# Output projection of the first token tile by head pairs inside the two later attentions

**Trace summary.** The page is one execution under the profiler, slowest core; times in us unless marked ns, Lnnn a source line. Parts: engine busy times, 40 slices in busy tenths (PEclk is TensorE's granted clock), DMA queues, the critical chain, the costliest instruction groups (busy, mean ns, idle before and its releaser), DMA issues. The chain is left out here.

```text
span 2387.5 us, 24600 instructions
## 1 busy us (share of the span) xinstructions
PE 1903.9 (80%) x9143; PEld 1022.9 (43%) x9143; DVE 1350.7 (57%) x3261; ACT 327.3 (14%) x812; POOL 554.9 (23%) x567
## 2 busy tenths in 40 slices
PE   6998766666678699988877777798999988777776
PEld 4665433333365464444323222384654444323322
DVE  2633110000057658767777876556487688778865
ACT  1052000000021420010100000113301100000000
POOL 1000000000000115434434343100134444344432
PEclk9999888878889899999999999999999999999999
DMA  9987999999988359999999999894499999999997
GB/s 388 411 250 314 432 428 429 428 429 429 396 302 347 109 219 399 421 421 422 409 422 420 421 400 421 355 360 175 169 401 421 422 421 418 420 419 413 412 422 298
DMA packets 146903, 894.78 MB, mean 375 GB/s; under 512 B 18428, under 2 KB 30556, under 8 KB 63580
## 3 DMA queue, kind: packets, MB, share of 16 engines
q0 software_dynamic: 73728, 536.90, 54.4%
q1 hardware_dynamic: 73052, 356.25, 37.5%
HBM read 889.68 MB, written 3.42 MB: 374 GB/s over the span
## 5 line engine op out<-in xcount | busy, mean ns | idle before, releaser
L1662 PE MATMUL psum<-sb_area 128*128 128x512 f32 x2048 | 983.8, 618 | 234.4 <-DVE sb_area L2262 230.9
L2280 DVE CUSTOM_DVE_ANT_0 sb_area<-sb_area 128x1024 f32<-128x1024 f32 x512 | 626.0, 1224 | 272.2 <-DMA sb_area<-in_peer_uv,sb_peer_e 269.4
L761 POOL DMA_INDIRECT sb_area<-in_peer_uv,sb_peer_e x512 | 537.3, 1049 | 1028.3 <-PE psum L1662 733.1
L1662 PEld LDWEIGHTS psum<-sb_area 128*128 128x128 f32 x2048 | 377.1, 194 | 720.7 <-DVE sb_area L2262 372.3
L1358 PE MATMUL psum<-sb_area 128*32 128x256 f32 x2048 | 171.6, 508 | 132.5 <-DMA sb_area<-in_moe_w_gu 130.5
L1897 DVE COPY sb_area<-psum 128x128 f32<-128x128 f32 x32 | 9.3, 292 | 393.1 <-PE psum L1370 393.1
L1076 ACT ACTIVATE sb_small<-sb_small 128x2 f32<-128x2 f32 x256 | 52.1, 203 | 1153.6 <-DVE sb_small L2280 1153.6
L2262 DVE SCALAR_TENSOR_TENSOR sb_area<-sb_ident,sb_small,sb_area 128x128 f32<-128x128 f32 x512 | 156.5, 346 | 54.9 <-ACT sb_small L1076 50.4
L1358 PEld LDWEIGHTS psum<-sb_area 128*32 128x32 f32 x2048 | 82.6, 144 | 220.8 <-DMA sb_area<-in_moe_w_gu 144.5
L1131 PE MATMUL psum<-sb_area 128*128 128x256 f32 x784 | 172.9, 382 | 3.5 <-DVE sb_area L1734 3.2
L743 POOL TENSOR_SCALAR_AFFINE_SELECT sb_area<-sb_area 128x256 f32<-128x256 f32 x1 | 0.4, 408 | 749.9 <-DVE sb_area L2090 749.9
(11 more groups left out here) (299 smaller groups left out, 1381.3 us busy)
## 6 DMA issues: line engine op xcount, KB each, us to landing
sb_area<-in_moe_w_gu SPq DMA_DIRECT2D x30, 4096.0 KB, 33.3
sb_area<-in_ada_w SPq DMA_DIRECT2D x72, 1024.0 KB, 12.9
sb_area<-in_moe_w_dn SPq DMA_DIRECT2D x32, 2048.0 KB, 24.0
sb_area<-in_peer_w_q SPq DMA_DIRECT2D x8, 2048.0 KB
sb_area<-in_sb_w_in SPq DMA_DIRECT2D x6, 2048.0 KB
sb_area<-in_odd_w_in SPq DMA_DIRECT2D x6, 2048.0 KB
sb_area<-in_even_w_in SPq DMA_DIRECT2D x5, 2048.0 KB
sb_area<-in_moe_w_gu SPq DMA_DIRECT2D x4, 2048.0 KB, 21.3
```

Of the source, the lines that this page charges most:

```text
L761: pool.indirect_dma_start(uv_rows[s], None, rows, bass.IndirectOffsetOnAxis(ap=peer_e[:, m:m + 1], axis=0)).then_inc(named(f"uv_loaded{s}" ...
L1662: last = pe.matmul(ps[:, 4 + 2 * t + half, :], diag[:, s, :], uv_rows[s][:, D + half * HALF:D + (half + 1) * HALF], start=(k == 0), stop=( ...
L2280: dve.tensor_tensor_reduce(uv_rows[s][:, 0:D], uv_rows[s][:, 0:D], h_tok[:, m // P, :], 1.0, 0.0, ALU.mult, ALU.add, dots[:, m % BODY:m % ...
```

**Starting point.**

| | us |
|---|---|
| time, median of 3 runs | 2389.01 (2386.35 to 2390.53) |
| the profiled execution, span | 2387.5 |
| PE busy | 1903.9 (80%) |
| DVE busy | 1350.7 (57%) |
| ACT busy | 327.3 (14%) |
| all matmuls of the output projections (three stages), PE busy | 84.2, 192 instructions of 593 ns |
| gathers of expert rows in the chain that ended last | 8% of the span |

**Reference program.**

```python
def second_block(x, c, ...):
    c_act = jax.nn.silu(c)
    for layer in range(DEPTH_2):                      # 2 layers: even, odd
        mod = (c_act @ ada_w[layer] + ada_b[layer])[:, None, :]
        sh1, sc1, g1, sh2, sc2, g2 = jnp.split(mod, 6, axis=-1)
        h = rmsnorm(x, norm_mix[layer]) * (1.0 + sc1) + sh1
        y = even_mixer(h, ...) if layer % 2 == 0 else odd_mixer(h, ...)
        x = x + g1 * y                                # g1 is the "conditioned row" of the mixer
        h = rmsnorm(x, norm_ffn[layer]) * (1.0 + sc2) + sh2
        x = x + g2 * peer_ffn(h, ...)
    return rmsnorm(x, norm_final)

def even_mixer(h, ...):                               # 8 heads of 64, then 4 differential heads of 128
    o_a = dsa_attention(...)
    o_b = diff_attention(...)                         # ends: rmsnorm(o, subln_g) * (1.0 - lam_init)
    return jnp.concatenate([o_a, o_b], axis=-1) @ w_out

def odd_mixer(h, w_in, b_forget, w_out):              # 16 heads of 64
    o = forgetting_attention(...)
    return o @ w_out

def peer_ffn(h, w_q, sub_keys, u, v):                 # per token: find 128 of 16384 experts, gather their rows
    q = (ht @ w_q).reshape(T, PEER_HEADS, 2, PEER_QDIM // 2)
    ...
```

**Patch.**

- The products of token tile 0 with the output weights, both halves, are issued pair by pair inside the attention. Odd layer: from iteration 4 on, block i-4 after the values of pair i-3; the last block after the attention. Even layer: block 4 ahead of and blocks 5, 6 after the values of iteration 9, block 0 ahead of and blocks 7, 1, 2 after those of iteration 10, block 3 after the attention. The half that would collide with the attention's banks goes to PSUM bank 7.
- The conditioned row is made before the even attention and in iteration 1 of the odd one.
- The norm of the differential heads is exp(-0.5 ln(mean + eps)) on ScalarE, one pipeline stage earlier, with a table that holds both functions loaded ahead; the spreading product and the scaling move into iteration 8.
- `project_out` keeps its old order for the first stack; the products of tile 1 stay behind (`project_second`).

```diff
--- before.py
+++ after.py
@@ -119,6 +119,7 @@
         var = sb("var", [P, NT])
         std = sb("std", [P, NT])
         rstd = sb("rstd", [P, NT])
+        eps = sb("eps", [P, 1])
         small = sb("small", [P, 256])
         rel_near = sb("rel_near", [P, T])
         rel_far = sb("rel_far", [P, P])
@@ -513,6 +514,11 @@
             n = groups_of(stage)[-2][0]
             return 2 * (n % 2), 2 - 2 * (n % 2)
 
+        def out_bank(n, t):
+
+            late = n in (groups_of("even")[-1][0], groups_of("odd")[-2][0])
+            return 7 if late and t == 0 else 2 * (n % 2) + t
+
         def turned_bank(stage, t, half):
 
             if stage not in TILED:
@@ -712,6 +718,7 @@
                                     base=0, pattern=[[-1, P]], channel_multiplier=1))
             pool.sem_inc(ident_made, 1)
             step(pool.memset(ones[:, :], 1.0))
+            step(pool.memset(eps[:, :], EPS))
             step(pool.memset(neg_ones[:, :], -1.0))
             step(pool.memset(zeros[:, :], 0.0))
             step(pool.memset(causal_add[:, :], 0.0))
@@ -963,6 +970,8 @@
                 for i in range(PAIRS_OF + 3):
                     if i < PAIRS_OF:
                         exps(i)
+                    if stage == "odd" and i == 1:
+                        take_row("odd", 2)
                     if 2 <= i < PAIRS_OF + 2:
                         take_turned(i - 2)
                     if stage == "even" and i == PAIRS_OF - 1:
@@ -972,9 +981,10 @@
                         act.wait_ge(named("latent_dve"), SUBLN)
                         act.activation(oT[:, 4:8, :].rearrange("p h t -> p (h t)"), ps[:, 2:4, :].rearrange("p b n -> p (b n)"),
                                        ACT.Copy, scale=subln_col[:, 0:1]).then_inc(named("diff_act"), 1)
-                    if stage == "even" and i == PAIRS_OF + 1:
-                        act.wait_ge(named("diff_dve"), 1)
-                        act.activation(diff_std, diff_std, ACT.Sqrt).then_inc(named("diff_act"), 1)
+                    if stage == "even" and i == PAIRS_OF:
+                        act.wait_ge(named("diff_pe"), 1)
+                        step(act.activation(diff_std, ps[:, 7, 0:T], ACT.Ln, bias=eps[:, 0:1], scale=0.5 / HEAD))
+                        act.activation(diff_std, diff_std, ACT.Exp, scale=-0.5).then_inc(named("diff_act"), 1)
                     if i >= 3 and not is_diff(stage, order[i - 3]):
                         take_pair(i - 3)
 
@@ -989,6 +999,7 @@
             act.activation(kv_std, kv_std, ACT.Sqrt).then_inc(named("latent_act"), 1)
             take(*even[1])
             take(*even[2])
+            act.preload_act_table_set("natural_log_exp_and_others")
             act.wait_ge(named("latent_dve"), LAM_SUM)
             act.activation(lam_exp, lam_sum, ACT.Exp).then_inc(named("latent_act"), 1)
 
@@ -1005,10 +1016,10 @@
                 take(*even[3 + i])
             for n, g in even[7:9]:
                 take(n, g)
+            take_row("even", 2)
             act.wait_ge(ada_sums, 7)
             softmax_attention("even")
 
-            take_row("even", 0)
             def peer(stage):
                 L = layer_of(stage)
                 groups_here = groups_of(stage)
@@ -1106,7 +1117,6 @@
             for n, g in groups_of("odd"):
                 take(n, g)
             softmax_attention("odd")
-            take_row("odd", 2)
             peer("peer1")
             roots("all")
 
@@ -1159,14 +1169,14 @@
                                             ident[:, :])
                     last.then_inc(xt_done, 1)
 
-            def out_products(n, g, t, ks):
+            def out_products(n, g, t, ks, first=0, final=KC - 1):
 
                 for k in ks:
-                    last = pe.matmul(ps[:, 2 * (n % 2) + t, :], oT[:, k, t * P:(t + 1) * P], wring[n % 3][:, k, :],
-                                     start=(k == 0), stop=(k == KC - 1), skip_group_check=True)
+                    last = pe.matmul(ps[:, out_bank(n, t), :], oT[:, k, t * P:(t + 1) * P], wring[n % 3][:, k, :],
+                                     start=(k == first), stop=(k == final), skip_group_check=True)
                 return last
 
-            def project_out(stage, row_too):
+            def project_out(stage):
 
                 (na, ga), (nb, gb) = groups_of(OUT_OF[stage])[-2:]
                 pe.wait_ge(w_loaded[na % 3], w_turns(na))
@@ -1174,12 +1184,26 @@
                 out_products(na, ga, 0, range(KC)).then_inc(named("out_begun"), 1)
                 pe.wait_ge(w_loaded[nb % 3], w_turns(nb))
                 pe.wait_ge(proj_out, nb - 1)
-                if row_too:
-                    pe.wait_ge(row_loaded, 16 * ROW_TURN[OUT_OF[stage]])
                 out_products(nb, gb, 0, range(KC)).then_inc(named("out_begun"), 1)
+                project_second(stage)
+
+            def project_second(stage):
+
+                na, ga = groups_of(OUT_OF[stage])[-2]
                 out_products(na, ga, 1, range(5))
                 transpose_tile(stage, 0)
                 out_products(na, ga, 1, range(5, KC)).then_inc(proj_done, 1)
+
+            def project_first(stage, ks):
+
+                order = PAIR_ORDER[stage]
+                for k in ks:
+                    for n, g in groups_of(stage)[-2:]:
+                        if k == order[0]:
+                            pe.wait_ge(w_loaded[n % 3], w_turns(n))
+                        last = out_products(n, g, 0, (k,), order[0], order[-1])
+                        if k == order[-1]:
+                            last.then_inc(named("out_begun"), 1)
 
             def transpose_norm(stage):
 
@@ -1328,7 +1352,7 @@
                     stick_values(i - 2)
             make_row("mix1", 4)
             pe.wait_ge(av_out, PAIRS_OF)
-            project_out("moe", False)
+            project_out("moe")
             out_products(*groups_of("mix1")[-1], 1, range(KC)).then_inc(proj_done, 1)
             def moe_pass(p):
                 def dispatch(j, h):
@@ -1502,14 +1526,38 @@
                         scores(i)
                     if 2 <= i < PAIRS_OF + 2:
                         turn(i - 2)
-                    if stage == "even" and i == PAIRS_OF:
+                    if stage == "odd" and i == 1:
+                        make_row("odd", 2)
+                    if stage == "even" and i == 3:
+                        pe.wait_ge(row_loaded, 16 * ROW_TURN["even"])
+                    if stage == "even" and i == PAIRS_OF - 1:
                         pe.wait_ge(named("diff_act"), 1)
                         for h in range(DIFF_HEADS):
                             last = pe.matmul(ps[32 * h:32 * (h + 1), 7, 0:T], ones[:, 0:32], diff_sq[:, h, :], start=True, stop=True,
                                              skip_group_check=True)
                         last.then_inc(named("diff_pe"), 1)
+                    if stage == "even" and i == PAIRS_OF:
+                        pe.wait_ge(named("diff_act"), 3)
+                        for h in range(DIFF_HEADS):
+                            last = pe.matmul(ps[:, 2 + h // 2, h % 2 * T:(h % 2 + 1) * T], ident[:, 32 * h:32 * h + 1].broadcast_to([P, P]),
+                                             diff_std, start=True, stop=True, skip_group_check=True)
+                        last.then_inc(named("diff_pe"), 1)
+                    if stage == "even" and i == PAIRS_OF + 1:
+                        pe.wait_ge(named("diff_dve"), 1)
+                        project_first("even", (4,))
+                    if stage == "even" and i == PAIRS_OF + 2:
+                        project_first("even", (0,))
                     if i >= 3:
                         weigh(i - 3)
+                    if stage == "even" and i == PAIRS_OF + 1:
+                        project_first("even", (5, 6))
+                    if stage == "even" and i == PAIRS_OF + 2:
+                        project_first("even", (7, 1, 2))
+                    if stage == "odd" and i == 4:
+                        pe.wait_ge(row_loaded, 16 * ROW_TURN["odd"])
+                        pe.wait_ge(mod_made, 9)
+                    if stage == "odd" and i >= 4:
+                        project_first("odd", (i - 4,))
 
             transpose_norm("even")
             hT_made("even")
@@ -1546,20 +1594,15 @@
             project(*even[7])
             sum_third(6)
             project(*even[8])
+            pe.wait_ge(proj_out, even[8][0])
+            make_row("even", 2)
             turn_row(6)
             pe.wait_ge(proj_out, even[8][0] + 1)
             pe.wait_ge(named("idx_relu_done"), IDX_HEADS)
             softmax_attention("even")
-            make_row("even", 0)
-            pe.wait_ge(named("diff_dve"), 2)
-            pe.wait_ge(named("diff_act"), 2)
-            for h in range(DIFF_HEADS):
-                last = pe.matmul(ps[:, 2 + h // 2, h % 2 * T:(h % 2 + 1) * T], ident[:, 32 * h:32 * h + 1].broadcast_to([P, P]),
```

(24 more changed lines are left out.)

**Outcome.** Change in run time: -0.34%.

The changed kernel takes 2379.95 us (median of 8 runs, 2376.71 to 2382.86) against 2388.98 us (8 runs, 2384.36 to 2391.43): ratio 0.9966, 95% interval 0.9958 to 0.9975, 8.1 us less by the ratio. Timed a second time it gave 0.9975 (0.9966 to 0.9983), 6.0 us less by the ratio. The profiled execution has a span of 2377.8 us.

A forecast was written before the change was run, and what follows sets the result against it. The prediction took a serial chain between attention and expert gathers to bound the kernel; 5 us saved in the even layer and about 7 in the odd made 12 us, giving 2377 us, between 2369 and 2384.

The forecast's parts named there:

- the chain between attention and first gather: From the last pair to the first gather: a serial chain, not a full engine, binds; its saving reaches the end in full.
- The odd layer's sum: Odd layer, scores of iteration 4 to second residual: 37.5 us before, 29.6 after; gain about 7 us, allowing for waits.
- The even layer's sum: Even attention tail: scaling near 825.7, last product near 841.5 to 842, 1.4 us of residual no longer hidden; gain 5 us.
- Denser work may lift the clock: Even tail: granted clock of 0.66 before might rise with denser work; named as the doubt, no size in us given.
- The rival: Inside the attentions: 28 inserted products at half clock, 0.86 us more each, cost 24 us against 12 saved; slower, chance 0.04.

**Why the forecast had the direction right and the size too large.**

The forecast was 12 us saved, 7 in the odd layer and 5 in the even one, 2377 us. Measured were 8.1 us (ratio 0.9966) and, timed again, 6.0 us (0.9975). The main cause of the gain is the odd layer, where TensorE multiplies finished blocks of tile 0 inside the attention instead of behind it. From the scores of iteration 4 to the second residual it takes 37.5 us in all three kernels whose odd layer lacks the change, and 31.3 to 32.6 us in five profiles with it. The whole stretch from the first bias addition of the odd attention to its first gather of expert rows is 73.5 to 74.1 us without the change and 66.3 to 68.6 with it, 5 to 8 us less. The even layer gave less than half of the gain: with the change in the even layer alone the kernel was 2.4 us faster (ratio 0.9990, 0.9980 to 0.9999). The change in the odd layer alone was not timed; what the two timings of the whole change leave for it is 4 to 6 us.

**That the chain between attention and first gather decides, and passes its gain on: right, as far as the scatter shows.** From the second residual to the first gather it takes 23.3 us before and 23.1 after, and from the first gather of the even layer to its last 644.6 and 643.7 us. TensorE's busy time hardly changed (1903.9 and 1897.3 us). Between the first even gather and the odd attention, though, the time varies from 765.7 to 772.3 us from profile to profile, as much as the gain itself; that every microsecond saved reaches the end is not shown.

**The odd layer's sum, 37.5 us down to about 30: right, slightly short.** It came out at 31.9 us from the scores of iteration 4 to the second residual. The iterations with a block in them take 4.98, 4.38 and 4.82 us where 4.2 were assumed. TensorE's own work nearly fills them: it is busy for 13.2 of these 14.2 us, and before for 8.8 of the 11.1 us of the same three iterations. In the first profile iteration 4 was also reached 1.4 us earlier, 11.4 us behind the first bias addition, at a clock of 1.00; in the four others it was reached after 12.7 to 13.7 us, no earlier than without the change (12.8 to 13.4). So that 1.4 us came in the one profile in which the clock did not fall, and is no steady part of the gain. The spreading of the row, moved into iteration 1, is worth about its own 2 us: with the row made late it took 34.1 us from the scores of iteration 4 to the second residual, 2.3 and 2.8 more than in the two profiles of the changed kernel. In the timed runs that did not show (0.9970 with the row late, 0.9966 and 0.9975 with it early).

**The even layer's sum, 5 us: the mis-sized term.** Its parts one by one, at the clock that the kernel before had there (0.79):
- The scaling of the differential heads was forecast to end 37.5 us behind the first bias addition. It started at 38.2 and 38.8 us and takes 1.22, so it ended 1.9 and 2.6 us late. The squares it waits for began 29.3 and 30.0 us behind that mark, about as before the change (29.9). Most of the delay is that the sums of the squares, a pair's values and a pair's turning behind them ran at half clock: the sums took 1.08 us, against 0.64 us where unread products kept the clock up. In the profile with such products whose clock stayed at 1.00 throughout, the scaling still ended 0.8 us later than forecast.
- Behind the scaling all 16 products of tile 0, 13.7 us, and two pairs' values still have to run on TensorE. That was in the forecast, and it is why the term was small at all: the first block issued is a differential one, and it can't be issued before the scaling. The forecast's own addition has a slip: behind the first block it names six more at 1.7 us, but there are seven. On its time axis six give a last product at 839.5 us, and only seven, 841.2, come near the 841.5 to 842 that it used. With blocks 0 and 1 issued first, block 0 ahead of the spreading of the norm, where TensorE had stood still for 1.71 us, the stretch from first bias addition to first gather fell from 79.1 and 79.8 us to 77.5 at the same clock, and the kernel from 2381.4 to 2376.4 us.
- So at an equal clock the even stretch went from 82.3 and 83.2 us (the kernel before, and the same with unread products in its odd layer) to 79.1 and 79.8, a gain of 2.5 to 4.0 us, not 5.

**"Denser work may lift the clock": wrong in the even layer.** Between pair 5's turning and the sums of the squares the changed kernel has a new gap on TensorE: the sums were moved ahead of a pair's values, so TensorE waits there for 3.0 us in two profiles and 3.8 in the two others, and does nothing. In two of four profiles with this code the granted clock over the 16 us of the tail was 0.57, and the even stretch was 82.0 and 82.6 us; in the other two it was 0.79, and the stretch 79.1 and 79.8. That is about 3 us given back in two profiles of four, and can explain why the timed gain of the even layer, 2.4 us, is at the lower end of what an equal clock gives. With the gaps filled by 18 products whose results nothing reads, the clock was 0.89 and 1.00 and the stretch 79.7 and 78.0 us. The first is no shorter than the unfilled stretches at 0.79, as its spreading of the norm still took 3.15 us, and the second is the shortest of the six; neither reached the 82 us and more. The Trainium skill, "TensorE: Matmul & The Clock Gate", section "What's actually happening", has it that "the default state is throttled, and activity releases the throttle", and that what it looks at runs freely, not in step with the kernel; by that rule the same code is granted different clocks in different executions, and the four profiles agree.

**The rival, inserted products at half clock that hold up the pairs, 2401 us: did not happen.** In the odd attention the four instructions of an inserted block took 1.98 us each time, also in the profiles where the clock had fallen ahead of iteration 4, and in the even one the first block took 1.88 us. At half the clock it would be some 3.7 us, an estimate by the forecast's 0.86 us more for each of the block's two products.

**Was the odd gain the clock's?** In the first profile it looked so: 0.57 before and 1.00 after in the early odd attention. For the most part it was not. The kernel before with 8 unread products in iteration 1, where the change spreads the row, had 0.82 there, took 74.1 us for the stretch and was not faster (ratio 1.0004, 0.9996 to 1.0013). And the 5 to 6 us from iteration 4 on were gained in every profile with the change, whether the clock over 4 to 16 us of the stretch was 1.00 or 0.72. Where the clock fell early the stretch was 1 to 2 us longer, and no more.

**Exponential and logarithm in place of the square root.** The table load of 1.28 us and the reciprocal of 1.75 us left the tail as forecast, but they had not set its length. In the kernel before (start, duration):

```profile
824.50 1.28 ACT L977 ACT_TABLE_LOAD   x1
...
826.25 1.75 DVE L2117 RECIPROCAL sb_area<-sb_area 128x256 f32<-128x256 f32 x1 [4.72 <-ACT sb_area L977]
...
830.91 1.89 PE L1557 MATMUL psum<-sb_area,sb_ident 128*128 128x256 f32 x8
```

The reciprocal was done at 828.0, while TensorE was spreading the conditioned row from 827.6 on and began to spread the norm only at 830.9. It was the row's spreading that this part of the tail waited for. The logarithm and the exponential take 0.47 and 0.42 us with no load between. The Trainium skill, "ScalarE activation tables: per-element evaluation and per-set limits", section "What a function is on this engine", says that two functions of one set need no switch and two of different sets are one load of 1283 ns apart; the trace agrees, with 1.28 us for the load between exponential and logarithm in the odd layer, where the set is not chosen by hand, and none in the even one. What is left in the chain are ScalarE's copy of a turned pair, the logarithm and the exponential in a row, for which TensorE stands still for 1.71 us.

**Left open.** The changed kernel with the 18 unread products in its even attention was 7 us faster than without them in both timings. The even stretch shows 2 to 3 of them. Another 4.0 and 6.6 us lie between the first even gather and the odd attention, of which 1.5 to 2.1 are lost again in a longer odd stretch. Most of them are in the odd projections, where, in one profile each, TensorE waits 1.1 us for weights instead of 3.9, and the 32 instructions behind the wait take 14.0 us at a granted clock of 1.00 instead of 17.0 at 0.82. The transfers there stand behind a 16 KB store that landed in 3.3 and 3.4 us with the unread products and in 3.9 to 5.0 in all others. What the filling has to do with that store was not found. Nor was it found why the even attention begins anywhere from 785.0 to 788.5 us; 3 us of the difference between the profile before and the first one after lie ahead of it.

**What to carry to other kernels.**

When a product is moved up into a pipeline, ask first which operand of the accumulation comes last and issue it last: here a block issued ahead of a wait of 1.7 us, and one more ahead of a pair's values, were worth 2 us in their stretch, and a row of 16 products that all begin behind the late operand moves only as far as that operand. A wait moved ahead of independent work makes a gap on TensorE, and the gap can cost more than its length by the half clock behind it. Where the clock falls from case to case, one profile of a stretch is one draw: compare from a mark inside the stretch, look at the granted clock beside it, and take several.

**What the runs showed of the hardware.**

The same code, profiled four times, spent 79.1, 79.8, 82.0 and 82.6 us in the same stretch, with granted clocks of 0.79, 0.79, 0.57 and 0.57 in its tail; a difference of two single profiles of 3 us means nothing there. Unread products in gaps of the even attention went with a kernel 7 us faster (0.9935 and 0.9947 against 0.9966 and 0.9975), but the same trick in the odd attention of the kernel before made no difference (1.0004). There TensorE was busy for only 8.8 of 11.1 us over three iterations, so it did not set the pace alone.

A longer wait of TensorE for weights was followed by a lower clock: behind 1.1 to 2.6 us the same 32 instructions ran at 1.00 in 14.0 us, behind 3.1 to 3.3 us at 0.89 in 15.7, behind 3.9 us at 0.82 in 16.9 and 17.0. And where a store of 16 KB took 1.4 us longer to land (4.7 against 3.3 us), the wait for weights 50 us later was 2.8 us longer; that the one brought on the other was not tried.
